# A decoder step on one core: the first modulation group by output columns, and an alternating order of the projection units

### What does this kernel compute?

```
mod = (silu(c) @ w_ada[l] + b_ada[l])               # 6 x D columns
sh1, sc1, gt1, sh2, sc2, gt2 = split(mod, 6)
h    = rmsnorm(x, norm_mix[l]) * (1 + sc1) + sh1
proj = h @ w_in[l]
q1, k1, v1, lr, g1, qkv, a_raw, b_raw, z = split(proj)
qkv  = silu(conv4(concat(state_conv, qkv)))         # a causal convolution over 4 tokens
...                                                 # GLA heads on q1, k1, v1, g1; gated delta heads on qkv, z
x = x + gt1 * (concat(o1, o2) @ w_out[l])
x = x + gt2 * ffn(rmsnorm(x, norm_ffn[l]) * (1 + sc2) + sh2)
```

### What was edited?

The first modulation group is loaded and computed by output columns: `ada_pair(j)` takes two chunks that hold all 1024 inputs for 256 columns of shift and the same 256 of scale, so tiles 2j and 2j+1 are known when both are there. Four accumulations (one for each 32 columns of the array, over two inputs each) are folded by four matmuls with a 0/1 matrix, which also turns them. TensorE runs tiles 0 and 1 of units 0 to 3 between the pairs, then 2 and 3, then 4 and 5; the last two tiles of these units run in the usual loop. x is loaded ahead of all chunks, and the chunks 2 to 7 behind the first two parts of w_in. From the seventh unit on, in both layers, pairs of units with and without convolution alternate. The exponentials of the first GLA tile move from u == 17 to i == 24. The zeros for the expert rows are written behind the last state of layer 0, from 128 columns read eight times over. `ring_order`, `used` and `SLOTS` have the same rules as before.

```diff
+IN_ORDER = [0, 1, 2, 7, 3, 8, 4, 9, 5, 10, 6, 11, 12, 13, 14]
+UNIT = [u for s in IN_ORDER for u in (2 * s, 2 * s + 1) if u < UNITS]
+DONE = {u: i + 1 for i, u in enumerate(UNIT)}
...
-    yield from ada(0, *range(KD - 1))
-    yield from weights(AT_IN[0], 1)
-    yield from ada(0, KD - 1)
-    yield from weights(AT_IN[0] + 1, H_IN - 1)
+    yield from ada(0, 0, 1)
+    yield from weights(AT_IN[0], 2)
+    yield from ada(0, 2, 3, 4, 5, 6, 7)
+    yield from weights(AT_IN[0] + 2, H_IN - 2)
...
-        clear = w(0, D)
+        clear = sb("clear", [P, P])[:, :]
...
+            sp.dma_start(xT[:], A["xT"]).then_inc(S("x_in"), 16)
...
+                elif what[1] == 0:
+                    pair, half = what[2] // 2, what[2] % 2
+                    first = 2 * (pair // 2) + half
+                    columns = A["ada"][first:first + 5:4, :, :].rearrange("s p (r c) -> p r s c", r=4)
+                    columns = columns[:, :, :, (pair % 2) * 2 * P:(pair % 2 + 1) * 2 * P]
+                    sp.dma_start(raw[:, at % SLOTS, :].rearrange("p (r s c) -> p r s c", r=4, s=2), columns)\
+                      .then_inc(landed[at % SLOTS], 16)
...
-                if what == ("ada", 0, 3):
-                    sp.dma_start(xT[:], A["xT"]).then_inc(S("x_in"), 16)
...
-                if l == 0:
-                    after(po, "proj_mm", 0, 1)
-                    po.wait_ge(S("vec_own"), 1)
-                    for e in range(NE):
-                        po.dma_start(expert_rows(XROWS, e * MAXPASS), clear).then_inc(S("rows_clear"), 16)
...
                 store(O["gdn_s"][l, :, :, :, :], DS, "gdn_state_out")
+                if l == 0:
+                    po.wait_ge(S("vec_own"), 1)
+                    zeros = clear.unsqueeze(1).to_broadcast([P, D // P, P])
+                    for e in range(NE):
+                        po.dma_start(v3(expert_rows(XROWS, e * MAXPASS), D // P), zeros).then_inc(S("rows_clear"), 16)
...
+            def ada_pair(j):
+                for half in range(2):
+                    slot, value = place("ada", 0, 2 * j + half)
+                    pe.wait_ge(landed[slot], value)
+                    if j and half == 0:
+                        pe.wait_ge(S("ada_rows"), j)
+                    for q in range(4):
+                        k = 4 * half + q
+                        ins = mm(B[4][32 * q:32 * q + 32, :], small[:, k * NC_:k * NC_ + 32],
+                                 raw[:, slot, q * CH:(q + 1) * CH], half == 0, half == 1)
+                    ins.then_inc(S("ada_mm"), 1)
+            def fold_pair(j):
...
+                for b in range(4):
+                    ins = mm(B[5][:, b * NC_:(b + 1) * NC_], AROW[0][:, b * P:(b + 1) * P], cst("fold"), True, True)
+                ins.then_inc(S("ada_turned"), 1)
+            def project_pair(j):
+                for u in range(4):
+                    n = AT_IN[0] + u // 2
+                    split_in(pe, n)
...
+                    for k in (2 * j, 2 * j + 1):
+                        if u == 0:
+                            after(pe, "hl_in", 0, k + 1)
+                        mm3(PBANK[u][:, 0:T], wh[:, k, c], wl[:, k, c], hh[:, k, :], hl[:, k, :], k == 0, False)
+            for j in range(KD):
+                sum_squares(1, hT, j)
+            ada_pair(0)
+            fold_pair(0)
+            project_pair(0)
+            for j in (1, 2):
+                ada_pair(j)
+                fold_pair(j)
+            project_pair(1)
+            ada_pair(3)
+            fold_pair(3)
+            project_pair(2)
+            for l in range(DEPTH):
+                for i, u in enumerate(UNIT):
...
+                    for k in range(KD) if l or u > 3 else (6, 7):
...
                     ins.then_inc(S("proj_mm"), 1)
```

On ScalarE:

```diff
+            def first_norm():
+                for j in range(4):
+                    ada_pair_rows(j)
+                    if j == 0:
+                        high.to(AT_IN[0])
...
                 high.to(AT_IN[l] + 2)
...
-                for u in range(UNITS - 1):
-                    bank = PBANK[(u + 1) % 4]
-                    after(ac, "proj_mm", l, u + 2)
+                for i in range(1, UNITS):
+                    bank, u = PBANK[i % 4], UNIT[i] - 1
+                    after(ac, "proj_mm", l, i + 1)
...
-                    if u % 2 == 0:
-                        high.to(min(AT_IN[l] + u // 2 + LEAD, AT_OUT[l] - 1))
+                    if i % 2 == 1:
+                        high.to(min(AT_IN[l] + i // 2 + LEAD, AT_OUT[l] - 1))
...
-                    if u == 17:
+                    if i == 24:
                         exponentials(0)
```

On VectorE:

```diff
+            def first_norm():
...
+                for j in range(4):
+                    pair = slice(2 * j, 2 * j + 2)
+                    ada_pair_add(j)
...
+                    if j == 0:
+                        low.to(AT_IN[0])
...
+                    if j == 0:
+                        low.to(AT_IN[0] + 1)
+                low.to(AT_IN[0] + 2)
...
-                    after(ve, "proj", l, c + 2)
+                    after(ve, "proj", l, DONE[c + 1])
...
-                    if c % 2 == 0:
-                        low.to(AT_IN[l] + c // 2 + LEAD)
+                    low.to(AT_IN[l] + DONE[c + 1] // 2 - 1 + LEAD)
...
                 low.to(AT_IN[l] + 10)
                 after(ve, "conv_out", l, 16)
-                after(ve, "proj", l, 17)
+                after(ve, "proj", l, max(DONE[u] for u in range(13, 17)))
                 arguments(0)
                 low.to(AT_IN[l] + 12)
                 operands(0)
```

More of the change, by code:

```diff
@@ L167 @@
 N_CF = _pack(CF, [("ident", P), ("ones", P), ("tri", P), ("tri_s", TS), ("strict", P), ("seq", NSEQ), ("block", TS), ("seq4", NSEQ // 2), ("eps", 1),
-                  ("first_row", NE), ("limit", NE), ("first_taken", NE), ("first_more", NE)])
+                  ("first_row", NE), ("limit", NE), ("first_taken", NE), ("first_more", NE), ("fold", NC_)])
 CB = {}
@@ L197, in shape_constants @@
     put(f, CF, "first_more", np.tile(np.arange(NE) * (ROWS - CAP) - CAP - NO_MORE, (P, 1)))
+    put(f, CF, "fold", (i % 32 == j)[:, 0:NC_])
     put(b, CB, "level", np.concatenate(
@@ L791, in ada @@
                     slot, value = place("ada", x, k)
-                    if k == 0 and x:
-                        pe.wait_ge(S("ada_done"), x)
+                    if k == 0:
+                        pe.wait_ge(S("ada_done"), x + 3)
                     pe.wait_ge(landed[slot], value)
@@ new lines, in _ @@
+            fold_pair(0)
[9 more added lines that the diff above has]
+                for i, u in enumerate(UNIT):
+                    n = AT_IN[l] + i // 2
+                    if i % 2 == 0:
+                        split_in(pe, n)
+                    if i >= 4:
+                        after(pe, "proj", l, i - 3)
+                    wh, wl = (v3(x, KD) for x in parts(n))
+                    c = slice((u % 2) * P, (u % 2 + 1) * P)
+                    for k in range(KD) if l or u > 3 else (6, 7):
@@ L830, in _ @@
+                    if l and i == 8:
                         ada_turn(4)
@@ L1443, in ada_rows, with ada_pair_rows @@
                 act(AROW[x], ABANK[x][:, :], ACT.Copy).then_inc(S("ada_rows"), 1)
+            def ada_pair_rows(j):
+                ac.wait_ge(S("ada_mm"), 2 * j + 2)
+                if j:
+                    ac.wait_ge(S("ada_turned"), j)
+                act(AROW[0], B[4][:, :], ACT.Copy).then_inc(S("ada_rows"), 1)
+            def first_norm():
[3 more added lines that the diff above has]
+                        high.to(AT_IN[0])
+                    for k in (2 * j, 2 * j + 1):
+                        ac.wait_ge(S("hx_norm"), k + 1)
+                        act(hh[:, k, 0:TP], hT[:, k, 0:TP], ACT.Identity, bias=md(0)[:, k, 0:1]).then_inc(S("hh"), 1)
+                    pair = slice(2 * j, 2 * j + 2)
+                    ac.wait_ge(S("hs_norm"), j + 1)
+                    act(hh[:, pair, TP:], hT[:, pair, TP:], ACT.Copy).then_inc(S("hh_sample"), 1)
+                    if j == 0:
+                        high.to(AT_IN[0] + 1)
             def squares(sq, j, ready, v):
@@ L1450, in norm @@
             def norm(t, shift, parts):
[L1452 to L1458, removed]
+                rsqrt_seed_sum(t)
                 for k in range(KD):
                     if k in (1, 2):
-                        ac.wait_ge(S("hs_norm"), 2 * t - 2 + k)
+                        ac.wait_ge(S("hs_norm"), 2 * t + k)
                         if parts:
@@ L1476, in _ @@
                     high.to(AT_IN[l])
-                norm(2 * l + 1, 48 * l, True)
+                    norm(2 * l + 1, 48 * l, True)
+                else:
+                    rsqrt_seed(("norm", 1))
+                    first_norm()
                 high.to(AT_IN[l] + 2)
@@ L1816, in norm @@
                 scaled = v3(w(0, KD * TS), KD)
[L1817 to L1828, removed]
```

(39 more changed lines are left out.)

54 lines of the change are left out of this document (20 added, 34 removed).

### What does the profiler show before the change?

How to read it: one execution, slowest core, us unless ns; L and a number is a source line. 1 busy time by engine, 2 the same in 40 slices (tenths; PEclk the granted TensorE clock), 3 DMA queues, 4 the chain that set the end, 5 groups by cost and what they waited for, 6 DMA issues and landing times.

```text
span 1880.4 us, 25090 instructions
## 1 busy us (share of the span) xinstructions
PE 1790.8 (95%) x10228; PEld 1491.5 (79%) x10228; DVE 1423.3 (76%) x1695; ACT 1092.8 (58%) x1090; POOL 84.4 (4%) x70
## 2 busy tenths in 40 slices
PE   5998999999999998898999999999999999999976
PEld 2996676999988977777888888888888888888864
DVE  3866868555358759688888888888888888888976
ACT  3855333323327744427677767777676767777653
POOL 0100000000000000002000000000000000000540
PEclk8999999999999999998999999999999999999989
DMA  9646436643466453168999999999999999999970
GB/s 379 266 141 225 146 152 224 233 149 115 139 220 254 153 193 114 63 227 324 372 371 376 369 372 372 366 379 369 368 377 371 375 360 374 380 358 370 408 273 30
DMA packets 97368, 522.10 MB, mean 278 GB/s; under 512 B 8704, under 2 KB 9120, under 8 KB 45920
## 3 DMA queue, kind: packets, MB, share of 16 engines
q1 hardware_dynamic: 90336, 489.62, 69.0%
q0 software_dynamic: 6912, 30.81, 4.2%
HBM read 501.19 MB, written 19.21 MB: 277 GB/s over the span
## 4 chain that ended last, share of the span: by engine, by line
PE 75%; DVE 14%; ACT 4%; DMA 3%; POOL 2%; issue 1%; SPq 1%; DVEq 0%; ACTq 0%; POOLq 0%
PE bank L740 73%; DVE wlo L490 3%; DVE work L1933 1%; PE bank L1272 1%; DMA work<-y_rows,taken_at 1%; ACT L1418 1%; ACT work L1418 1%; ACT whi L484 1%; DMA raw<-in_ada 1%; DMA raw<-in_w_in 1%; SPq L613 1%; POOL work L701 1%; DVE hT L1837 1%; PE bank L995 1%; DVE work L1934 1%
## 5 line engine op out<-in xcount | busy, mean ns | idle before, releaser
L490 DVE TENSOR_TENSOR wlo<-raw,whi 128x2048 fp32r<-128x2048 f32 (+1 forms) x412 | 919.9, 2273 | 187.8 <-ACT whi L484 186.3
L484 ACT ACTIVATE whi<-raw 128x2048 fp32r<-128x2048 f32 (+1 forms) x412 | 759.4, 1888 | 85.7 <-PE bank L740 77.1
L740 PE MATMUL bank<-whi,hg_high 128*128 128x512 f32 x896 | 362.4, 404 | 1.7 <-DVE wlo L490 1.7
L740 PE MATMUL bank<-whi,hg_low 128*128 128x512 f32 x896 | 355.8, 397 | 0.0
L740 PE MATMUL bank<-wlo,hg_high 128*128 128x512 f32 x896 | 355.4, 397 | 0.0
L740 PE MATMUL bank<-hh,whi 128*128 128x320 f32 x944 | 297.7, 315 | 16.2 <-DVE hl L1863 5.5
L740 PE MATMUL bank<-hh,wlo 128*128 128x320 f32 x944 | 293.0, 310 | 0.0
L740 PE MATMUL bank<-hl,whi 128*128 128x320 f32 x944 | 292.9, 310 | 0.0
L1418 ACT ACTIVATE work<-bank 128x512 f32<-128x512 f32 (+5 forms) x199 | 90.6, 481 | 202.3 <-PE bank L740 181.0
L740 PEld LDWEIGHTS bank<-hh,whi 128*128 128x128 f32 x944 | 178.9, 189 | 35.3 <-issue 23.8
L740 PEld LDWEIGHTS bank<-whi,hg_low 128*128 128x128 f32 x896 | 169.5, 189 | 41.2
(11 more groups left out here) (293 smaller groups left out, 1760.9 us busy)
## 6 DMA issues: line engine op xcount, KB each, us to landing
raw<-in_moe SPq DMA_DIRECT2D x336, 1024.0 KB, 5.5
raw<-in_ada SPq DMA_DIRECT2D x56, 1024.0 KB, 5.2
raw<-in_w_in SPq DMA_DIRECT2D x30, 1024.0 KB, 7.9
raw<-in_gu SPq DMA_DIRECT2D x22, 1024.0 KB, 5.0
raw<-in_down SPq DMA_DIRECT2D x16, 704.0 KB, 4.0
raw<-in_w_out SPq DMA_DIRECT2D x8, 1024.0 KB, 4.9
x_rows<-work POOLq DMA_DIRECT2D x8, 512.0 KB, 11.0
work<-in_s_gdn POOLq DMA_DIRECT2D x2, 2048.0 KB, 12.6
```

Of the source, the lines that this page charges most:

```text
L484: ac.activation(whi[:, part(n), 0:width(n)], raw[:, slot, 0:width(n)], ACT.Copy).then_inc(S("w_high"), 1)
L490: ve.tensor_tensor(wlo[:, slot, 0:width(n)], raw[:, slot, 0:width(n)], whi[:, part(n), 0:width(n)], ALU.subtract).then_inc(S("w_low"), 1)
L740: return pe.matmul(out, lhsT, rhs, start=start, stop=stop, **k)
```

### How long did it take before?

| | |
|---|---|
| median of three runs | 1880.01 us (1879.67 to 1882.57) |
| the profiled execution | 1882.24 us |
| its span, first to last instruction | 1880.4 us |
| mean granted clock of TensorE | 0.983 |
| busy: PE, DVE, ACT | 1790.8, 1423.3, 1092.8 us |
| projection of layer 0, first matmul to last eviction's start | 39.44 to 149.91 us |
| first GLA transposes, layer 0 and layer 1 | 150.4 and 678.7 us |

### Did it help?

New time over old: 1.0117, so slower.

The changed kernel took 1902.39 us (median of 4 runs, 1901.52 to 1902.61), the kernel before 1879.84 us (4 runs, 1877.38 to 1882.57): a ratio of 1.0117 [1.0102, 1.0131], slower by some 22 us, where 16 were forecast. The profiled execution took 1902.51 us, its span 1900.7 against 1880.4, so +20.3 by spans. As in the prediction, units are numbered by their place in the order of work.

The account below looks back on a forecast made before the run. TensorE, holding most of the chain of waits, was taken as the bound. Layer 0 at +13.4 and layer 1 at +2.5 made +15.9 us on the median of 1880.01, given as 1896 us, range 1889 to 1906.

Parts of the forecast that it names:

- both waits: TensorE waits for weights 2 after unit 1 in layer 0, and 4.6 us at unit 26 in both layers.
- T: End of unit 1 in layer 0, forecast at 51.0 us; the opening was to win nothing by then.
- Rival (b): Opening: 1 KB pieces load at half the pace, last chunk at 52.8 us, T = 60.5, total 1905.4 us; chance 0.06.
- The slot hold: Layer 0: weights 2 wait for weights 0's slot until unit 1 ends; unit 10 begins at T + 39.3 us.
- (d): Layer 0: the load of weights 2 is hidden, unit 10 begins at 75.5 us, total 1881 us; chance 0.04.
- (e): The opening gains more than both waits take, needing T below 31.3 us; 1874.9 us at T = 30; chance 0.04.
- Units 10 to 25: Layer 0 projection: no VectorE-caused idle between units 12 and 24; 68.4 us to the end, without unit 26's wait.
- Unit 26: Both layers: TensorE idles 4.6 us for VectorE's low part of weights 13, behind GLA operands and late exponentials.
- Rival (c): Both layers: the exponentials are early enough and unit 26 doesn't wait, total 1886.7 us; chance 0.08.
- The sum: Layer 0 +13.4 us (163.3 against 149.9), layer 1 +2.5 us, together +15.9 us, given as 1896 us.
- rival (a): The clock falls at unit 26 too, 3.05 us more per layer, total 1902 us; chance 0.22.
- So the shift stays: Behind each projection: a serial chain begins with TensorE's next transposes, so the projections' time shift was to remain unchanged.

### Why was the prediction right, and where it was off?

**The direction and both waits** were right. The slot of weights 0 was named as the place of the first, the exponentials behind the eviction of unit 24 as the cause of the second; the runs took each away by itself and the time went with it.

**The opening, T.** 52.4 against 51.0 forecast. The fold, which no row had, takes 1.06 us (set at 0.85, already above the four transposes' 0.80, which were named as an upper bound and weren't one). The load was slower than "the pace of whole MBs": 363 GB/s where it had been 394, with the DMA engines full in both. The 363 is a mean with two parts of weights in it; from 25 us on, where only chunks in 1 KB pieces load, it was 348. The stretch of the opening in the kernel after, and its last part (columns as in the stretches above):

```profile
9.00:37.00 28.00, 19.42 (x100) 12.73 (x104) 10.75 (x20) 11.01 (x19) 0.00 (x0) 0.88 1.08 363
...
25.00:37.00 12.00, 9.24 (x60) 6.84 (x64) 5.44 (x9) 1.89 (x3) 0.00 (x0) 0.78 1.10 348
```

And a stretch as long in the opening of the kernel before:

```profile
5.00:33.00 28.00, 17.36 (x72) 5.85 (x72) 3.13 (x6) 8.41 (x15) 0.00 (x0) 1.00 1.04 394
```

It cost little, since TensorE's own serial work and not the last chunk ends the opening. Rival (b), half the pace, is out; its own sum was too low, since it doubled six chunks where all eight come in 1 KB pieces.

**The slot hold.** Forecast: eviction at T + 7.3, unit 3 at T + 13.2, unit 10 at T + 39.3. Measured: transposes at T + 7.1, unit 3 at T + 13.8, unit 10 at T + 39.8. The terms as printed add up to T + 39.1; 39.3 was written. The half clock behind the idle time, taken from the earlier trace rows, came as read, but the work in it took 6.75 us to unit 3's end, not 5.9. Rivals (d) and (e) are out: the load wasn't hidden, and the opening, with T at 52.4, gains nothing by itself. Where the slot was free (weights 2 in a chunk's slot), unit 10 began at 79.83 and not at (d)'s 75.5, since VectorE's low parts then set it.

**Units 10 to 25.** No idle time at all from 92.26 to 146.67, as forecast, and 54.39 us up to there, 3.52 for unit 25 and 10.56 for the last three make 68.5 against the 68.4 counted.

**Unit 26.** 4.64 us in both layers, forecast 4.6: the best-sized term, worked out from rows alone. Rival (c) is out. The table load took 1.28 us (147.12) and the first exponential came 1.30 after its start; the row of before, 1.38, decided rightly. By the figure of the Trainium skill (ScalarE: Activation LUTs, What ACT_TABLE_LOAD costs), about 2.66 us for a switch with its drain, the wait is estimated at 5.9; the trace does not agree.

**The step that was mis-sized** is the clock behind unit 26. The sum counted the wait at 4.6 and left the clock at 1.00, with 0.22 for rival (a). After 4.64 us of idle time the granted clock was 0.50 in both layers, and 2.7 and 1.6 us went with it, 4.3 of the 6.1 that (a) had priced. The Trainium skill (TensorE: Matmul & The Clock Gate, HAM oscillation) speaks of idle gaps that send the engine back to the slow level; the trace agrees here. The row that I set against rival (a), 2.3 us of idle time at 277 that cost nothing, was of a shorter gap, and it was one of two: the trace of before has the same 2.40 us of idle time at the same line in layer 1, ahead of 799.37, and there the clock did fall. The 3 us behind each in the kernel before, layer 0 and layer 1:

```profile
279.40:282.40 3.00, 3.00 (x21) 3.00 (x22) 3.00 (x4) 0.00 (x0) 0.00 (x0) 1.00 0.00 0
...
799.40:802.40 3.00, 3.00 (x13) 3.00 (x14) 3.00 (x4) 0.00 (x0) 0.00 (x0) 0.60 0.02 5
```

So in the trace at hand a gap half as long had gone either way, and (a) should have had more than its 0.22.

**The sum.** Layer 0 came out 4.7 above the forecast: 1.4 from T, 0.5 from the hold, 2.7 from the clock, 0.1 not placed. Layer 1's projection was to add 2.5 and came near 3.7, the clock again. Against that, the stretches between the layers got 1.6 us back, because half-clock stretches fell otherwise there. The size of such a shift I can't forecast; it stays open. That makes 20.2 us at the second mark where 15.9 were counted; the medians lie some 22.5 apart. "So the shift stays" left out the 2.9 us of the experts' matmuls behind that mark. The median of 1902.39 comes within half a us of rival (a)'s 1902, and that is luck: its clock was 1.8 too dear, T and the hold took 1.9 more than counted, and the 1.6 and the 2.9 were in no sum.

**Edits at nothing.** The clearing of the rows at its new place shows no wait behind it. That was not tried by itself.

### What carries over to other kernels?

In a ring of slots, moving an entry changes which entry frees its slot: count eight places back for each entry that moves, and ask when that one is used up, since an in-order queue holds every later load behind the first that must wait. When work is moved later on one engine, follow what stands behind it on the next engine in line; an independent job (here the last weight splits) belongs ahead of a wait that it doesn't need. And price a wait of several us on TensorE with the clock that follows it, from all rows of such waits that the trace has, since one row can be the exception.

### What was not expected of the hardware?

Chunks in 1 KB pieces kept the DMA engines full at 348 GB/s, where the opening of before, with chunks in 2 KB pieces, x and weights, ran at 394; the pieces alone were not varied. An idle time of 4.64 us in front of unit 26 was followed by a clock of 0.50 for some 5 us in layer 0 and for less in layer 1 (0.71 already from 688 to 690), with the same matmuls behind, so the loss differed by 1.1 us. In the four kernels that have this wait, eight waits in all, the loss was 1.6 to 2.8 us. The experts' matmuls of 512 columns ran 0.3% slower at the same clock in every kernel with the split opening, 2.9 us in all, with no cause found. And the last gather held TensorE for 4.2 to 4.9 us in nine of the ten profiled executions and for 9.97 in the other, which is more than some of the effects measured here.
